# Turning an item's seventh chunk between the halves of the sixth chunk's down products

### Which function is being tuned?

```python
D_MODEL = 1024
D_FF_EXPERT = 3584
...
    def expert_block(args):
        xb, e = args
        return (jax.nn.silu(xb @ w1[e]) * (xb @ w3[e])) @ w2[e]

    y_rows = lax.map(expert_block, (x_rows, block_e)).reshape(n_rows, d)
    y = jax.ops.segment_sum(y_rows.astype(F32) * row_gate[:, None], row_tok, num_segments=n + 1)[:n]
```

### What was edited?

The loop over chunks ends one chunk earlier and the sixth chunk stands by itself after it. There the seventh chunk's gated rows are turned (`turn`, `tail_turn`) between the two halves of the sixth chunk's down products and evicted into a buffer of their own, `ht_last`, which lies on space that the routing used. ScalarE evicts them ahead of rounding the sixth chunk's last piece ahead (13), and VectorE makes their low part between the two additions, ahead of splitting that piece. The diff, cut to its core (the last item's VectorE stream is changed in the same way):

```diff
@@ -214,6 +214,7 @@
         fold = at("fold", [P, CW], F32, route0)
         rtw = at("rtw", [1, 5, 128], F32, route0 + 2048)
         wr_hi = at("wr_hi", [P, KT, NE], F32R, route0 + 4608)
+        ht_last = at("ht_last", [P, 4, 2, P], F32R, route0)
         wr_lo = at("wr_lo", [P, KT, NE], F32R, route0 + 4864)
         pick = at("pick", [P, NT, NW], F32, base[0])
         ht = sb("ht", [P, 4, 2, P], F32R)
@@ -873,7 +874,7 @@
                     last = pe.transpose(ps[:, 4, f * P:(f + 1) * P], hid_e[:, f * P:(f + 1) * P], idt[:, :])
                 last.then_inc(t_done, 2)
 
-            def down(half, q, p, c_at):
+            def down(half, q, p, c_at, ht=ht):
 
                 if half == 0:
                     pe.wait_ge(ht_lo_done, q * 2 + 2)
@@ -950,8 +951,7 @@
                     up(1, half, 2 + half, n * IP)
                 if tail:
                     tail_up(1, 2, n * IP)
-                with pe.Fori(0, EC - 1) as c:
-                    q, at_ = n * EC + c, n * IP + c * 6
+                def gate_and_up(q, at_):
                     pe.wait_ge(se_ready, q * 2 + 2)
                     for half in range(2):
                         up(0, half, 4 + half, at_)
@@ -967,18 +967,25 @@
                         pe.wait_ge(tail_copied, q + 1)
                         tail_up(1, 6, at_)
                         tail_down(q, 8, at_)
+
+                with pe.Fori(0, EC - 2) as c:
+                    q, at_ = n * EC + c, n * IP + c * 6
+                    gate_and_up(q, at_)
                     for half in range(2):
                         down(half, q, 8, at_)
-                q, at_ = n * EC + (EC - 1), n * IP + 6 * (EC - 1)
-                turn(q)
+                q, at_ = n * EC + (EC - 2), n * IP + 6 * (EC - 2)
+                gate_and_up(q, at_)
+                down(0, q, 8, at_)
+                turn(q + 1)
                 if tail:
-                    tail_turn(q)
+                    tail_turn(q + 1)
+                down(1, q, 8, at_)
                 for b in range(2):
                     turn_rows(b, n + 1)
                 if tail:
-                    tail_down(q, 4, at_)
+                    tail_down(q + 1, 10, at_)
                 for half in range(2):
-                    down(half, q, 4, at_)
+                    down(half, q + 1, 10, at_, ht_last)
                 if not tail:
                     pe.sem_inc(tail_turned, EC)
 
@@ -1215,7 +1222,7 @@
 
                 act.activation(gate_e, ps[:, 0, :], ACT.Silu).then_inc(se_ready, 2)
 
-            def turned(q):
+            def turned(q, ht=ht):
                 act.wait_ge(t_done, q * 2 + 2)
                 act.activation(ht[:, :, 0, :], ps[:, 4, :].rearrange("p (f t) -> p f t", t=P), ACT.Copy) \
                     .then_inc(ht_hi_done, 2)
@@ -1295,8 +1302,7 @@
                     tail_silu_of(n * EC, n * IP + (2 + HELD))
                 round_ahead(6, start_)
                 round_ahead(7, start_)
-                with act.Fori(0, EC - 1) as c:
-                    q, at_ = n * EC + c, At(n * IP + c * 6, n * (IP // 6) + c)
+                def chunk(q, at_):
                     round_ahead(8, at_)
                     round_ahead(9, at_)
                     turned(q)
@@ -1306,11 +1312,20 @@
                     silu_block()
                     if tail:
                         tail_silu_of(q + 1, at_.pieces + (6 + HELD))
+
+                with act.Fori(0, EC - 2) as c:
+                    q, at_ = n * EC + c, At(n * IP + c * 6, n * (IP // 6) + c)
+                    chunk(q, at_)
                     for p in range(10, 14):
                         round_ahead(p, at_)
-                turned(n * EC + (EC - 1))
+                q, at_ = n * EC + (EC - 2), At(n * IP + 6 * (EC - 2), n * (IP // 6) + (EC - 2))
+                chunk(q, at_)
+                for p in range(10, 13):
+                    round_ahead(p, at_)
+                turned(q + 1, ht_last)
                 if tail:
-                    tail_copy(n * EC + (EC - 1))
+                    tail_copy(q + 1)
+                round_ahead(13, at_)
                 turned_rows(n + 1)
                 round_ahead(8, end_)
                 round_ahead(9, end_)
@@ -1945,8 +1960,8 @@
                 hidden(n * EC)
                 if tail:
                     hidden_tail(n * EC, n * IP + (4 + HELD))
-                with dve.Fori(0, EC - 1) as c:
-                    q, at_ = n * EC + c, n * IP + c * 6
+
+                def chunk(q, at_):
                     rest_ahead(8, at_)
                     rest_ahead(9, at_)
                     turned(q)
@@ -1957,15 +1972,27 @@
                     rest_ahead(12, at_)
                     if tail:
                         hidden_tail(q + 1, at_ + (8 + HELD))
+
+                with dve.Fori(0, EC - 2) as c:
+                    q, at_ = n * EC + c, n * IP + c * 6
+                    chunk(q, at_)
                     rest_ahead(13, at_)
                     dve.wait_ge(yacc_free, n + 1)
                     dve.wait_ge(y_ps, q * 3 + 3)
                     add(0)
                     dve.wait_ge(w_used, at_ + (MOE0 + 10))
                     add(1)
+                q, at_ = n * EC + (EC - 2), n * IP + 6 * (EC - 2)
+                chunk(q, at_)
+                dve.wait_ge(yacc_free, n + 1)
+                dve.wait_ge(y_ps, q * 3 + 3)
+                add(0)
+                turned(q + 1, ht_last)
+                rest_ahead(13, at_)
+                dve.wait_ge(w_used, at_ + (MOE0 + 10))
+                add(1)
+                turned_rows(n + 1)
                 q, at_ = n * EC + (EC - 1), n * IP + 6 * (EC - 1)
-                turned(q)
-                turned_rows(n + 1)
                 rest_ahead(8, at_)
                 dve.wait_ge(y_ps, q * 3 + 3)
                 add(0)
```

More of the change, by code:

```diff
@@ L2012, in item_last @@
                         hidden_tail(q + 1, at_ + (8 + HELD))
+                    if c == EC - 2:
+                        dve.wait_ge(yacc_free, n + 1)
+                        dve.wait_ge(y_ps, q * 3 + 3)
+                        add(0)
+                    if c == EC - 2:
+                        turned(q + 1, ht_last)
                     (rest_ahead if c < EC - 2 else none_ahead)(13, at_)
-                    dve.wait_ge(yacc_free, n + 1)
-                    dve.wait_ge(y_ps, q * 3 + 3)
-                    add(0)
+                    if c < EC - 2:
+                        dve.wait_ge(yacc_free, n + 1)
+                        dve.wait_ge(y_ps, q * 3 + 3)
+                        add(0)
                     dve.wait_ge(w_used, at_ + (MOE0 + 10))
```

### What did one profiled run look like?

How to read it: one execution, slowest core, us unless ns; L and a number is a source line. 1 busy time by engine, 2 the same in 40 slices (tenths; PEclk the granted TensorE clock), 3 DMA queues, 4 the chain that set the end, 5 groups by cost and what they waited for, 6 DMA issues and landing times.

```text
span 2006.7 us, 36474 instructions
## 1 busy us (share of the span) xinstructions
PE 1957.1 (98%) x13494; PEld 1590.1 (79%) x13495; DVE 1440.4 (72%) x1600; ACT 1120.9 (56%) x1247; POOL 105.4 (5%) x96
## 2 busy tenths in 40 slices
PE   7999999999999999999999999999999999999998
PEld 6888877777778888777777788888877787777776
DVE  6867534444357684777767799999677998777897
ACT  6532432332335422566656687777565877666776
POOL 0000000000000000300000010100100101000340
PEclk9999999999999999999999999999999999999998
DMA  5312732323123222577787799998777997877993
GB/s 201 106 64 80 266 105 74 114 64 124 63 90 99 69 68 78 179 285 260 259 285 284 280 375 395 372 393 315 254 274 271 378 394 290 294 265 280 394 395 131
DMA packets 218751, 449.97 MB, mean 224 GB/s; under 512 B 13152, under 2 KB 64368, under 8 KB 218704
## 3 DMA queue, kind: packets, MB, share of 16 engines
q1 hardware_dynamic: 210560, 421.05, 58.3%
q0 software_dynamic: 8144, 28.29, 3.8%
HBM read 432.11 MB, written 17.19 MB: 224 GB/s over the span
## 4 chain that ended last, share of the span: by engine, by line
PE 82%; DVE 9%; issue 3%; DMA 3%; ACT 2%; SPq 0%; DVEq 0%; ACTq 0%; POOLq 0%
PE ps L616 24%; PE ps L618 23%; PE ps L617 23%; PE ps L904 5%; DMA raw<-in_moe_w_dram 3%; PE ps L921 2%; DVE w_lo L1789 2%; DVE w_lo L1792 2%; PE ps L685 1%; PE ps L873 1%; DVE yacc L1901 1%; DVE w_lo L1352 1%; DVE ex L1373 0%; PE ps L640 0%; PE ps L990 0%
## 5 line engine op out<-in xcount | busy, mean ns | idle before, releaser
L1789 DVE TENSOR_TENSOR w_lo<-raw,w_hi 128x1024 fp32r<-128x1024 f32 x336 | 411.2, 1224 | 193.6 <-ACT w_hi L1210 179.6
L1210 ACT ACTIVATE w_hi<-raw 128x1024 fp32r<-128x1024 f32 x340 | 360.4, 1060 | 235.4 <-DMA raw<-in_moe_w_dram 199.6
L1792 DVE TENSOR_TENSOR w_lo<-raw,w_hi 128x1024 fp32r<-128x1024 f32 x336 | 411.1, 1224 | 10.0 <-ACT w_hi L1212 4.7
L1212 ACT ACTIVATE w_hi<-raw 128x1024 fp32r<-128x1024 f32 x340 | 360.0, 1059 | 46.6 <-DMA raw<-in_moe_w_dram 40.4
L616 PE MATMUL ps<-w_hi,xt 128*128 128x512 f32 x896 | 358.4, 400 | 2.8 <-issue 2.8
L618 PE MATMUL ps<-w_hi,xt 128*128 128x512 f32 x896 | 351.9, 393 | 0.0
L617 PE MATMUL ps<-w_lo,xt 128*128 128x512 f32 x896 | 351.1, 392 | 0.0
L616 PE MATMUL ps<-act_hi,w_hi 128*128 128x512 f32 x608 | 243.5, 400 | 5.0 <-DVE act_lo L1393 5.0
L618 PE MATMUL ps<-act_hi,w_lo 128*128 128x512 f32 x608 | 241.3, 397 | 0.0
L617 PE MATMUL ps<-act_lo,w_hi 128*128 128x512 f32 x608 | 241.1, 397 | 0.0
L616 PEld LDWEIGHTS ps<-w_hi,xt 128*128 128x128 f32 x896 | 168.5, 188 | 40.3 <-issue 4.6
(11 more groups left out here) (339 smaller groups left out, 2764.8 us busy)
## 6 DMA issues: line engine op xcount, KB each, us to landing
raw<-in_moe_w_dram SPq DMA_DIRECT2D x672, 512.0 KB, 7.4
raw<-in_w_in_dram SPq DMA_DIRECT2D x19, 1024.0 KB, 5.2
raw<-in_ffn_w_gate_dram SPq DMA_DIRECT2D x11, 1024.0 KB, 5.4
raw<-in_ffn_w_up_dram SPq DMA_DIRECT2D x11, 1024.0 KB, 5.4
raw<-in_ffn_w_down_dram SPq DMA_DIRECT2D x11, 1024.0 KB, 4.9
raw<-in_w_out_dram SPq DMA_DIRECT2D x8, 1024.0 KB, 5.0
y_rows<-mult POOLq DMA_DIRECT2D x1, 8192.0 KB, 28.8
y_rows<-yacc POOLq DMA_DIRECT2D x7, 512.0 KB, 7.2
```

The source lines that it names most:

```text
L1210: act.activation(slot_hi[p % 6][:, 0:half], raw6(p)[:, 0:half], ACT.Copy).then_inc(w_hi_half, 1)
L1212: act.activation(slot_hi[p % 6][:, half:PIECE], raw6(p)[:, half:PIECE], ACT.Copy).then_inc(w_hi_done, 1)
L1789: dve.tensor_tensor(slot_lo[p % 6][:, 0:half], raw6(p)[:, 0:half], f32(slot_hi[p % 6][:, 0:half]), ALU.subtract)
L1792: dve.tensor_tensor(slot_lo[p % 6][:, half:PIECE], raw6(p)[:, half:PIECE], f32(slot_hi[p % 6][:, half:PIECE]), ALU.subtract).then_inc(w_lo ...
```

### How long did it take before?

| what | value |
|---|---|
| time before, median of 3 runs | 2008.49 us (2006.43 to 2012.9) |
| the profiled execution's own time | 2008.42 us |
| its span | 2006.7 us |
| TensorE busy | 1957.1 us, 98% |
| VectorE busy | 1440.4 us, 72% |
| ScalarE busy | 1120.9 us, 56% |
| tail turns (L912) | 28 |
| TensorE's wait for a transfer before turning rows (L937), once, in the last item | 1.0 us |

### Did it help?

Change in run time: +2.4%.

With the change the kernel takes 2055.88 us (median of 4 runs, 2054.76 to 2058.02) against 2007.46 us before: ratio 1.0242, 95% interval 1.0226 to 1.0257. It is 48 us slower, six times the 8 us forecast. The profiled execution took 2058.02 us, with a span of 2056.4 us.

The account below looks back on a forecast made before the run. TensorE was taken to bound the kernel from 850 us on. Four items with a tail (6.4 us slower), three without (nothing) and the last (1.7 us slower) summed to 8.1 us slower, 2016.5 us, between 2010.5 and 2021.

Parts of the forecast that it names:

- waits at item ends: TensorE's waits where items end: 7.7 us before the down products and 2.4 us before the tail's, which the change can remove.
- The tail's gated rows come too late for the new place: Four items with a tail: TensorE stalls about 3 us after the first half, second half behind it; 6.4 us slower together.
- Items without a tail gain nothing, as VectorE runs without a gap: Ends of three items: VectorE's same operations are permuted, so the wait only changes its name; gain nothing.
- The last item loses 2.8 us and gets 1.1 us back: Last item: second half moves behind the late gated rows, 2.8 us, and about 1.1 us of waits go; 1.7 us slower.
- The most that could be gained: Removable TensorE waits at item ends: at most 10.1 us, from 7.7 us and 2.4 us.
- all 7.7 us of waits for the turned rows' low part: TensorE's waits before the down products, all counted as lying at item ends and removable: 7.7 us.
- the 4.8 us that the sum takes off for the four items with a tail: Vanishing waits in those items: 2.4 us and about 0.6 us each of the 7.7 us, set against 11.2 us.
- The sum of the order, 8.1 us: Whole kernel: 6.4 us for four items with a tail, nothing for three without, 1.7 us for the last; 8.1 us slower.

### Why was the prediction wrong?

**The main cause was not in it.** The kernel is 48 us slower chiefly because the sixth chunk was written out a second time in TensorE's program, so that the loop over items no longer stayed in its instruction memory and was loaded again. With the chunk written out in the old order, and nothing else changed, the kernel took 2052.15 us, 43.6 us above before, with 65 instruction packets in place of 30 and four waits of 7.7 to 11.5 us at item starts. With the new order in the loop of six and nothing written out it took 2021.81 us and 30 packets. With code that never runs, added to the kernel before to the same count of 732 products, it took 2075.05 us. The step that failed is the one that took the diff for a change of order alone: the prediction added up waits at item ends and put the cost of the added code at nothing, without a reason. In its place the runs show 36.5 us of waits for code in the changed kernel, against one such wait of 2.8 us before. The page before held a hint: 30 packets and one "issue" wait of 2.8 us on TensorE, at the start of the second item.

The Trainium skill's page "Runtime: NRT & Kernel Launch", section "Instruction fetch mechanics", says that a taken branch to code outside the current window of two pages makes the engine wait for the fetch. The runs agree that such a wait comes, with 7 to 19 us in the kernels above. The same section has the memory refilled in blocks of 256 instructions; two of these would not hold the loop of 499 products, at least 998 instructions, which loads nothing more after the start of its second item, so for the size the measurement decides.

**The tail's gated rows come too late for the new place: right.** The prediction had TensorE stall about 3 us in each of four items, since the rows hang on a piece that lands late and the change does nothing for it. Measured are 2.71, 2.99, 2.87 and 2.64 us. With the new order kept in the loop of six, moving the tail's turn and its eviction back behind the second half took the kernel from 2021.81 to 2008.45 us.

**Items without a tail gain nothing, as VectorE runs without a gap: right.** Where the kernel before waits 0.86 us for the turned rows, the changed one waits 0.76 us for the second addition.

**The last item loses 2.8 us and gets 1.1 us back: the loss is right, its weight not.** Its wait came, 2.70 us, and a wait of 1.0 us for a transfer in that item went. But with the tail's turn moved back the same 2.70 us is still there and the kernel takes the time of before: all of TensorE's named waits from 840 us on come to 14.4 us in that run, against 16.1 us before, so small gains elsewhere cover it.

**The most that could be gained was read too high.** The prediction counted all 7.7 us of waits for the turned rows' low part as waits at item ends, which the change could remove. Three of these ten, 2.7 us together, lie in the chunks of the last item and stay with the new order in the loop. They are not in the 4.8 us that the sum takes off for the four items with a tail.

**The sum of the order, 8.1 us, was too small.** The order alone costs 13.2 us, measured with nothing written out. Its waits add 7.7 us, close to the forecast. The profiled span is 15.4 us longer, and the other 7.7 us of it is TensorE's busy time (1964.8 against 1957.1 us). In that trace the clock falls to its lower level, 1.2 of 2.4 GHz, at five places where the kernel before kept it at 1.00. Three lie behind waits of the new order, two of the four for the tail's rows (3.02 and 2.74 us) and the last item's 2.70 us: there seven or eight products come every 0.43 us and not every 0.23 us, an estimated 1.5 us each, 4.6 us together. This answer of the clock to an idle TensorE is the missing term. The other two, near 176 and 998 us, are also there with the tail's turn moved back, so they are not what it costs. The Trainium skill's page "TensorE: Matmul & The Clock Gate", section "What's actually happening", says that the clock is gated by how busy the array has lately been, and the trace agrees: granted clock 0.79 over 1562 to 1570 us, around the wait of 3.02 us, where the kernel before has 1.00 at the same item's end.

The two parts don't simply add: 43.6 and 13.2 us are 56.8 us, and the change costs 48. The waits for code are 40.9 us with the chunk written out in the old order and 36.5 us in the change. In the former TensorE also waits 6.1 us for the tail's gated rows, a wait that the change has inside its 11.2 us. There the second half of the weight piece that VectorE splits ahead of these rows lands later: ScalarE waits 1.35 to 1.61 us for it in the four items, 0.17 to 0.21 us before. Why it lands later is open.

### What carries over to other kernels?

Before a loop body is written out a second time, for a special last pass say, count what the whole enclosing loop then holds on that engine, branches not taken included, and look at the instruction queue's packets in the profile: here the loop of 499 products was loaded once, and the loops of 732 again and again. A branch in the loop was far cheaper here: with it the new order kept 30 packets, and in its best form it took the time of before. And an operation moved to an earlier place in an engine's order must have its inputs there at that time; if a late transfer sets them, all that stands behind it waits too, and on TensorE the products after the wait can run at the lower clock.

### What did the runs show of the hardware?

- TensorE's loop over items keeps its code with 499 products (30 packets on the instruction queue in the whole run) and reloads it with 732 (64 or 65). Where between these it tips was not tried. A product appears in the profile as a weight load and a matmul, so 499 are at least 998 instructions and 732 at least 1464. The Trainium skill's page "Runtime: NRT & Kernel Launch", section "Instruction fetch mechanics", gives TensorE's instruction memory as 2048 instructions; counted in the program with registers, branches and semaphores, and each product as two, the loop of 732 products is 1547 instructions. It is below that figure and was reloaded all the same, and the measurement decides.
- A branch taken once in six passes of the chunk loop shows no wait of its own: the kernel with it has one wait named "issue" of 2.4 us from 840 us on, where the kernel before has one of 2.8 us.
- The clock falls around the waits for code too. Stretches after the change (length, TensorE busy with the count of its instructions, granted clock, DMA share, GB/s):

```profile
1180.00:1190.00 10.00, 6.06 (x16) 0.55 1.02 401
...
1600.00:1610.00 10.00, 1.53 (x4) 0.60 1.04 375
```

  The granted clock falls to 0.55 and 0.60 around the waits of 9.80 and 9.82 us, which is near the lower level, 1.2 GHz of 2.4 GHz. The same rows show a DMA share of 1.02 and 1.04: there the code is fetched while the weight loads keep the transfer engines full. The first wait of the change, 7.25 us, has a DMA share of 0.56, the other three, 9.6 to 9.8 us, have 1.03 to 1.04; with the dead code it is 11.85 us at 0.31 against 17.7 to 18.7 us at 1.02 to 1.03. That full transfer engines lengthen the fetch would fit; it was not tested by itself.
